# The sum of squares of every RMS norm kept in float32 and handed to TensorE as two bf16 parts, in an eight-core decoder trunk

**Profile.** How to read it: one execution, slowest core, us unless ns; L and a number is a source line. 1 busy time by engine, 2 the same in 40 slices (tenths; PEclk the granted TensorE clock), 3 DMA queues, 4 the chain that set the end, 5 groups by cost and what they waited for, 6 DMA issues and landing times.

```text
span 2815.2 us, 41944 instructions; the slowest of 8 cores (2785.6 to 2815.2 us)
## 1 busy us (share of the span) xinstructions
PE 2711.2 (96%) x14416; PEld 1287.8 (46%) x14416; DVE 1241.1 (44%) x2148; ACT 1209.4 (43%) x1934; POOL 520.3 (18%) x705
## 2 busy tenths in 40 slices
PE   3999999999899999999999999997999999999998
PEld 1444444444344444444444444443444444444447
DVE  3577777771332232231323677761343243342432
ACT  4787777862233132141223666642343242241321
POOL 5555555340000000000002444230000000000001
PEclk9999999999999999999999999998999999999999
DMA  9754444489423323224355465567021120220110
GB/s 188 153 117 106 105 106 106 117 154 179 136 55 77 84 63 91 68 64 103 79 108 135 139 176 154 176 133 170 30 90 49 42 90 3 89 75 16 61 60 31
DMA packets 112400, 279.97 MB, mean 99 GB/s; under 512 B 12352, under 2 KB 14912, under 8 KB 105408
## 3 DMA queue, kind: packets, MB, share of 16 engines
q1 hardware_dynamic: 93040, 198.65, 23.5%
q0 software_dynamic: 19152, 78.65, 17.2%
HBM read 284.59 MB, written 67.11 MB: 125 GB/s over the span
## 4 chain that ended last, share of the span: by engine, by line
PE 86%; DMA 5%; ACT 2%; issue 2%; DVE 1%; POOL 1%; another core or an unknown queue 1%; DVEq 0%; ACTq 0%; SPq 0%; POOLq 0%
PE ps L712 42%; PE ps L1091 28%; PE ps L1208 4%; PE ps L980 3%; PE ps L1262 3%; DMA xs<-sb_arena 2%; PE ps L1024 2%; PE ps L953 2%; DMA sb_arena<-w_in 1%; DMA sb_arena<-xs 1%; DMA sb_arena<-x 1%; ACT L408 1%; PE ps L1245 0%; POOL sb_arena L661 0%
## 5 line engine op out<-in xcount | busy, mean ns | idle before, releaser
L712 PE MATMUL ps<-sb_arena 128*128 128x512 bf16 x6144 | 1374.6, 381 | 25.8 <-DVE sb_arena L702 19.7
L712 PEld LDWEIGHTS ps<-sb_arena 128*128 128x128 bf16 x6144 | 595.0, 98 | 727.4 <-issue 42.2
L1091 PE MATMUL ps<-sb_arena 128*128 128x512 bf16 x3840 | 836.9, 380 | 0.0
L1080 ACT ACTIVATE sb_arena<-ps 128x512 bf16<-128x512 f32 x512 | 305.3, 597 | 874.0 <-PE ps L712 840.5
L1091 PEld LDWEIGHTS ps<-sb_arena 128*128 128x128 bf16 x3840 | 374.3, 98 | 448.6 <-issue 2.8
L1082 DVE TENSOR_TENSOR sb_arena<-sb_arena 128x512 bf16<-128x512 bf16 x512 | 219.1, 428 | 509.2 <-ACT sb_arena L1080 507.4
L702 DVE SCALAR_TENSOR_TENSOR sb_arena<-ps,sb_arena 128x512 f32<-128x512 f32 x192 | 142.8, 746 | 408.0 <-PE ps L1091 316.8
L658 ACT ACTIVATE sb_arena<-sb_arena 128x512 f32<-128x512 f32 x273 | 168.1, 624 | 335.4 <-DVE sb_arena L1119 283.3
L685 DVE SCALAR_TENSOR_TENSOR sb_arena<-sb_arena 128x512 f32<-128x512 f32 x256 | 198.6, 804 | 49.4 <-ACT sb_arena L667 33.4
L689 ACT ACTIVATE sb_arena<-sb_arena 128x512 bf16<-128x512 f32 x256 | 178.6, 720 | 69.8 <-DVE sb_arena L685 52.7
L629 POOL DMA_DIRECT2D sb_arena<-ada_w x72 | 39.6, 550 | 819.8 <-PE ps L610 801.1
(11 more groups left out here) (123 smaller groups left out, 1810.6 us busy)
## 6 DMA issues: line engine op xcount, KB each, us to landing
xs<-sb_arena SPq DMA_DIRECT2D x192, 256.0 KB, 3.7
sb_arena<-xs SPq DMA_DIRECT2D x96, 512.0 KB, 6.2
sb_arena<-xs SPq DMA_DIRECT2D x192, 256.0 KB, 4.2
sb_arena<-w_ff POOLq DMA_DIRECT2D x32, 1024.0 KB, 21.9
sb_arena<-ada_w POOLq DMA_DIRECT2D x72, 256.0 KB, 4.9
sb_arena<-x SPq DMA_DIRECT2D x64, 256.0 KB, 4.7
out<-sb_arena SPq DMA_DIRECT2D x64, 256.0 KB, 2.6
sb_arena<-x SPq DMA_DIRECT2D x24, 512.0 KB, 7.3
```

Of the source, the lines that this page charges most:

```text
L712: parts = [(lambda e, kc=kc: e.matmul(bk(B), w[:, kc, col0:col0 + 128], hT[:, kc, :], start=kc == 0, stop=kc == 7), [wb, hb[kc]], c_mm(512 ...
L1080: act(lambda e, B=B, q=q: e.activation(out=rt[:, q, :], in_=bk(B), func=AF.Relu), [B], [rtb[q]], k, c_act(512, True))
L1091: return pe([(lambda e, fc=fc, c=c, B=B: e.matmul(bk(B), w2[fc // 4][0][:, fc % 4, c * 128:(c + 1) * 128], hid[:, fc, :], start=fc == 0, s ...
```

**Timings so far.**

- median of three runs: 2820.31 us
- the profiled execution: 2816.86 us
- its slowest core (core 2), first to last instruction: 2815.2 us
- spans of its eight cores: 2785.6 to 2815.2 us
- PE busy (14,416 matmuls): 2711.2 us
- DVE busy: 1241.1 us
- ACT busy: 1209.4 us
- POOL busy: 520.3 us
- chain that ended last: PE 86%, DMA 5%, ACT 2%, issue 2%

**Task.**

```python
def rmsnorm(x, g):
    xf = x.astype(jnp.float32)
    inv = lax.rsqrt(jnp.mean(xf * xf, axis=-1, keepdims=True) + EPS)
    return (xf * inv).astype(x.dtype) * g
...
for layer in range(2):
    sh1, sc1, g1, sh2, sc2, g2 = ada_modulation(c, ada_w[layer], ada_b[layer])
    h = rmsnorm(x, norm_mix_g[layer]) * (1.0 + sc1) + sh1
    # layer 0: short gated convolution and HGRN2 recurrence, one projection in, one out
    # layer 1: gelu, layer norm, a causal 128x128 mixing of positions, projection out
    y = mixer(h)
    x = x + g1 * y
    h = rmsnorm(x, norm_ffn_g[layer]) * (1.0 + sc2) + sh2
    hid = jnp.square(jax.nn.relu(jnp.einsum('bsd,df->bsf', h, w_ff1[layer])))
    x = x + g2 * jnp.einsum('bsf,fd->bsd', hid, w_ff2[layer])
return rmsnorm(x, final_g)
```

**Change tried.** In `norm_stats` the seventh addition writes f32 into `dst` like the six before it. ScalarE then copies `dst` to bf16 in `sqt` part 0, VectorE writes `dst` less that copy, as bf16, into part 1, and two matmuls add both parts. In `last_tile` the sum over chunks 0 to 6 is split in the same way after chunk 6, the square of chunk 7 stays f32, and a third matmul adds it with an f32 matrix `onesf` of 1/1024. No load, no key and no other operation is edited, but the whole program is scheduled anew. A short description that came with the change speaks of held weights, of a last tile in halves and of a moved projection. The kernel before has the weights held and the last tile in halves, and the diff has no line on any of the three.

```diff
-                to, b_to = (dst, b_dst) if c < 7 else (sqt[:, 0, :], sqb[0])
-                G.add(adds, lambda e, c=c, to=to: e.tensor_tensor(out=to, in0=dst, in1=tmp[:, c % 2, :], op=ALU.add),
-                      [b_dst, tmpb[c % 2]], [b_to], key, c_pool2(512) if adds == "pool" else c_dve(512))
-            pe([(lambda e: e.matmul(bk(Bn), onesD, sqt[:, 0, :], start=True, stop=True), [sqb[0], b_onesD],
-                 c_mm(512))], [Bn], key)
+                G.add(adds, lambda e, c=c: e.tensor_tensor(out=dst, in0=dst, in1=tmp[:, c % 2, :], op=ALU.add),
+                      [b_dst, tmpb[c % 2]], [b_dst], key, c_pool2(512) if adds == "pool" else c_dve(512))
+            act(lambda e: e.activation(out=sqt[:, 0, :], in_=dst, func=AF.Copy), [b_dst], [sqb[0]], key, c_act(512))
+            dve(lambda e: e.tensor_tensor(out=sqt[:, 1, :], in0=dst, in1=sqt[:, 0, :], op=ALU.subtract),
+                [b_dst, sqb[0]], [sqb[1]], key, c_dve(512))
+            pe([(lambda e, i=i: e.matmul(bk(Bn), onesD, sqt[:, i, :], start=i == 0, stop=i == 1),
+                 [sqb[i], b_onesD], c_mm(512)) for i in range(2)], [Bn], key)
...
+                onesf, b_onesf = tile(Region([(con.spans[0][0], NBYTES)]), "onesf", [128, 128], F32)
+                dve(lambda e: e.memset(onesf, 1.0 / D), [], [b_onesf], base, 0.2)
...
-                        sq, b_sq = (dst, b_dst) if c == 0 else (tmp[:, c % 2, 0:H], tmpb[c % 2]) if c < 7 else \
-                            (sqt[:, 1, 0:H], sqb[1])
+                        sq, b_sq = (dst, b_dst) if c == 0 else (tmp[:, c % 2, 0:H], tmpb[c % 2])
...
+                        if c == 6:
+                            act(lambda e, dst=dst: e.activation(out=sqt[:, 0, 0:H], in_=dst, func=AF.Copy), [b_dst],
+                                [sqb[0]], k, c_act(H))
+                            dve(lambda e, dst=dst: e.tensor_tensor(out=sqt[:, 1, 0:H], in0=dst, in1=sqt[:, 0, 0:H],
+                                                                   op=ALU.subtract), [b_dst, sqb[0]], [sqb[1]], k,
+                                c_dve(H))
...
+                    parts = [(lambda e, i=i, Bn=Bn: e.matmul(bk(Bn)[:, 0:H], onesD, sqt[:, i, 0:H], start=i == 0,
+                                                             stop=False), [sqb[i], b_onesD], c_mm(H))
+                             for i in range(2)]
+                    parts.append((lambda e, Bn=Bn, sq=sq: e.matmul(bk(Bn)[:, 0:H], onesf, sq, start=False, stop=True),
+                                  [b_sq, b_onesf], 4 * c_mm(H)))
+                    pe(parts, [Bn], k + 4)
```

More of the change, by code:

```diff
@@ L1036, in last_tile @@
                         if 0 < c < 7:
-                            to, b_to = (dst, b_dst) if c < 6 else (sqt[:, 0, 0:H], sqb[0])
-                            dve(lambda e, sq=sq, dst=dst, to=to: e.tensor_tensor(out=to, in0=dst, in1=sq, op=ALU.add),
-                                [b_dst, b_sq], [b_to], k, c_dve(H))
+                            dve(lambda e, sq=sq, dst=dst: e.tensor_tensor(out=dst, in0=dst, in1=sq, op=ALU.add),
+                                [b_dst, b_sq], [b_dst], k, c_dve(H))
                         if c in (2, 3):
@@ L1043, in last_tile @@
                                  [xb], k, c_pool2(H))
-                    Bn = bank("norm")
-                    pe([(lambda e, i=i, Bn=Bn: e.matmul(bk(Bn)[:, 0:H], onesD, sqt[:, i, 0:H], start=i == 0,
-                                                        stop=i == 1), [sqb[i], b_onesD], c_mm(H)) for i in range(2)],
-                       [Bn], k + 4)
+                        if c == 6:
[4 more added lines that the diff above has]
+                                c_dve(H))
+                    Bn = bank("norm")
+                    parts = [(lambda e, i=i, Bn=Bn: e.matmul(bk(Bn)[:, 0:H], onesD, sqt[:, i, 0:H], start=i == 0,
[4 more added lines that the diff above has]
+                    pe(parts, [Bn], k + 4)
                     act(lambda e, dst=dst, Bn=Bn: e.activation(out=dst, in_=bk(Bn)[:, 0:H], func=AF.Ln, bias=epsc,
```

**After the run.** About level: a run takes 0.49% more time than it did.

The kernel before has a median of 2819.1 us (four executions, 2816.9 to 2820.9), and the changed kernel took 2830.6 and 2835.0 us. The ratio of the two is 1.0049 [1.0025, 1.0073]. In a second job, on another chip, it is 1.0091 [1.0056, 1.0127]. So the change makes the kernel slower, by 14 us of 2819 by the first ratio and 26 us by the second. In the first job no core was at 0.98.

The account below looks back on a forecast made before the run. PE, busy 96% of the span, was taken to bound the kernel. Matmuls 8.2, stall 0, `phase_m1` entry -1.3, first mixer's order 1.0 and last tile 0.3 gave 8.2 us on 2820.3: 2828.5 us, range 2820 to 2837.

Parts of the forecast that it names:

- the likeliest case: Whole kernel: the forecast itself, 2828.5 us, with chance 0.53; slower in all had 0.67.
- the late stream of weights: Rival at `phase_ffn(0)`: the weight stream doesn't start earlier, so its stall costs +5.0 us; 2833.5 us, chance 0.14.
- the table loads in a head's chain: Rival in the first mixer: eight more ScalarE table loads make PE wait, 10.3 us; 2838 us, chance 0.10.
- Term 1: All `norm_stats` calls: one more 512-column matmul each, 38 of them paid at 0.216 us, 8.2 us.
- Term 2: Norm's chain: copy and subtraction add 1.5 us before the matmul, paid only at the 13.90 us stall in `phase_ffn(0)`.
- Term 3: First-tile stall in `phase_ffn(0)`: chain +1.5, norm earlier in PE's order +3.5, earlier weight stream -5.0; sum 0 us.
- Term 4: Entry of `phase_m1`: the norm's 1.26 us stall goes because the norm stands 32 matmuls later; -1.3 us.
- term 5: First mixer's new order: eight more ScalarE table loads and heads changing places, mostly covered; +1.0 us.
- Term 6: Last tile: additional bf16 matmuls and an f32 one in place of a bf16 one; 0.3 us, bounds 0.1 and 2.
- Term 7: Entry of `phase_ffn(1)`: PE's order is the same but for 8 matmuls, so nothing is counted.
- a steady tile of the first mixer longer by 1.2 us: Sign against the prediction, first mixer: a steady tile longer by over 1 us.
- waits of L665 for the subtraction in `phase_m1`: Sign against the prediction: the norm's matmul waits there or in `phase_ffn(1)`, putting 1.5 us into every tile.

Follow-up runs that it names:

- e2: The changed kernel's added operations, with all other operations in the order of the kernel before; 1.0035 [1.0002, 1.0069] of the kernel before.
- e4: e2 with one matmul in place of the norm's pair, still waiting for copy and subtraction; 1.0009 [0.998, 1.0037] of the kernel before.
- e7: e2 with each subtraction later in VectorE's queue, two places in the first mixer, one in `phase_m1`; 1.0076 [1.0044, 1.0109] of the kernel before.
- e3: The operations of the kernel before in the changed kernel's order, the added ones dropped after scheduling; 1.0009 [0.9977, 1.0042] of the kernel before.
- e10: The changed kernel with tile 1's norm in `phase_ffn(0)` behind 180 second matmuls in place of 96; 1.0052 [1.0021, 1.0083] of the kernel before.
- e11: e3 with tile 1's norm in `phase_ffn(0)` behind 180 second matmuls; 0.9995 [0.9973, 1.0017] of the kernel before.
- e6: e2 with tile 1's norm in `phase_ffn(0)` behind 212 second matmuls in place of 112; 0.9996 [0.9962, 1.003] of the kernel before.
- e12: The kernel before, unchanged, profiled and timed once more; 1.0002 [0.9965, 1.0038] of the kernel before.

**Why the prediction was right, and where it fell short.**

The forecast was 2828.5 us and slower; two executions gave 2830.6 and 2835.0. The time lies in the range and the sign is that of the likeliest case. The size is short: the stages lost 15.3 us, not 8.2. That the time lies in the range is in part luck: the range reached up to 2837 for the sake of two rivals, the late stream of weights and the table loads in a head's chain, and what filled it was a cost that none of the terms had. Point by point, from the stages' differences:

- **Term 1, 8.2 us of matmuls: right.** 0.216 us each is what e2 and e4 differ by wherever PE is dense (2.8 us for 13 in the rest of `phase_ffn(1)`, 0.21 for one in a steady tile of the first mixer).
- **Term 2 is the step that failed.** The 1.5 us of the chain itself was right (1.66 less 0.15). "So 1.5 us is paid in one place" was wrong. It is paid in the first mixer too (3.1 us by e2, with 1.7 for its matmuls taken off, 3.6 by e4), and in `phase_m1` (2.0 us by e2 and by e4). The prediction looked for cover only ahead of the norm's matmul, 1.9 us and more, and that cover held in the steady tiles. It priced the operations on VectorE and ScalarE at nothing because these engines have room. But VectorE takes its queue in order, as the rows of e4 show (the product started at 411.72, right behind the subtraction that had waited): what counts is who stands behind the new operation, how long that one can be late, and how long the new one waits at the head. In the first mixer this was the product for the transposes, with 0.9 us of cover against 1.3 us, and with the subtraction behind it (e7) the cost went. In `phase_m1` a part is PE's own wait for the subtraction, 0.3 to 1.3 us in e4; the rest isn't explained.
- **Term 3, 0 us (bounds -1.9 to +5.0): inside the bounds.** The first tile lost 2.4 us between the means, 0.4 of it the pairs of matmuls. On core 7 the first four weights were issued 88.5 to 86.2 us ahead of the phase's first second-matmul before, and 95.1 to 89.7 after: one of them 6.6 us earlier, the last 3.5. The 5.0 us taken were a little too much. The first tile also differs by 1.7 us between two profiles of before, so the rest of this term can't be told.
- **Term 4, -1.3 us, and term 5, +1.0 us.** The stall at the entry of `phase_m1` went, as said. As a price of the order, the two were too small with opposite signs: the new order costs 2.8 us in the first mixer and saves 3.8 in `phase_m1` (e3), -1.0 in all against -0.3 forecast. The second mixer's waits for L1245, which the order removed, were in the trace of before, and the prediction left them out. The rival by which all of the eight table loads fall on PE (10.3 us) didn't come about.
- **Term 6, 0.3 us: measured 0.6.** An f32 matmul of 256 columns costs 0.44 us, not the 0.22 that I took from the transposes. The Trainium skill, page "FP8 and Floating Point Precision", section on TensorE precision notes, gives four passes for a true FP32 matmul, and the trace agrees, with 0.44 us against 0.105 for bf16. The estimate of the sum by that page, 0.4 us higher, was the nearer one.
- **Term 7, 0: right as far as can be told.** The entry of `phase_ffn(1)` scattered by 10 us over all kernels, and no change moved it with a sign.

By measured sizes the sum is 8.2 (matmuls) + 3.3 and 2.0 (chain in the two mixers) + 2.0 (first tile) - 1.0 (order) + 0.6 = 15.1 us. Of the signs that were to show the prediction wrong, two appeared: a steady tile of the first mixer longer by 1.2 us, and waits of L665 for the subtraction in `phase_m1`, though only two of them, 1.0 us in all, and not in every tile. The waits point to term 2. The longer tile points to two steps: the new order alone makes it up to 0.8 us longer (e3, term 5) and the new operations alone as much (e2, terms 1 and 2).

What stays open: why the new order costs 2.8 us in the first mixer (the table loads, or the heads' places, weren't tried apart), what the chain costs inside `phase_m1` beyond PE's waits for the subtraction, and why e10 and e11 gained less than their first tile did.

**What to carry to other kernels.**

An operation put on an engine with room isn't free: look at who stands behind it in that engine's queue, add the time that the new operation waits at the head to its own length, and compare the sum with how early the one behind it was. Where a scheduler reorders the whole program, build the new operations in the old order and the old ones in the new order; here the order alone cost 2.8 us in one stage and saved 3.8 in another, which the time of the whole change doesn't show. And a long wait of the busiest engine at an operation that its followers don't need is a matter of order: here one dependency more removed 14 us. It does so with the change and without it, so it makes room for the change but doesn't make it free: beside the kernel before with the same repair it still costs 10 to 16 us.

**What the runs showed of the hardware.**

A float32 matmul of 256 columns is recorded as two matmuls and took 0.44 us, 4.2 times the bf16 one. The granted clock was 0.92 to 0.95 for 250 us of `phase_m1` on 20 of the 24 cores of three kernels in one job, and 0.99 to 1.00 for the same stretch in e6 and in both profiles of the kernel before, with PE busy for 97% of it or more in either case. `phase_m1` was 13 to 18 us longer there, as much as the whole change. The kernel before had a lower mean clock in that job too.

In the other jobs a core whose mean clock is 0.98 lost it early: on cores 6 and 7 of e12 the granted clock was 0.81 from 100 to 200 us and 0.94 from 200 to 300, and 0.98 to 1.00 on the other six; their first mixer took 697 us, the others' 676 to 680. Cores 2 and 3 of e3, with other operations in another order, have 0.81 and 0.93 in the same two stretches.
